# Two-layer decoder trunk on one core: the memory tokens are transposed once and kept in SBUF, instead of twice

## Chip, cores and metric

The kernel runs on one core of a Trainium2 chip. The metric is the device time of one execution in microseconds (us). PE is the matmul engine (PEld its weight loads), ACT the scalar engine, DVE the vector engine, SP the engine that issues most loads.

## What is computed

Two layers over 256 tokens of width 2048. In each layer a combined input projection gives the columns of the token mixer, of the queries into a memory of 256 tokens, and of the gates; the memory tokens are normalised with the layer's own weights and projected to keys and values:

```python
for i in range(DEPTH):                       # DEPTH = 2
    h = _rms_norm(x, pre_norm[i])
    proj = h @ w_in[i]
    ...
    mem_n = _rms_norm(mem, mem_norm[i])
    cross_out = _memory_cross_attention(q_mem, mem_n, w_kv_mem[i])
    branch = jnp.concatenate([tok_out, cross_out], axis=-1) * jax.nn.silu(gate)
    y = branch @ w_out[i]
    x = x + _rms_norm(y, post_norm[i])
```

`mem` is the same in both layers; only `mem_norm[i]` differs. Layer 0 mixes tokens by a short convolution, layer 1 by differential attention.

## The kernel before

**Precision by splitting.** Each fp32 operand is split into a high half (rounded to the type that PE multiplies in one pass) and a low half (the rest). ACT makes the high half, DVE the low half, and PE adds up the products of halves that matter.

**Weights.** SP loads the weights in units of 512 KB into a ring of four slots (`raw_ring`). ACT converts a unit to its high half (`high`, line 588), DVE subtracts to get the low half (`low`, line 794), PE uses both. SP loads the next unit into a slot when DVE has split the one in it. So up to four units stand split ahead of PE.

**Groups.** A *column group* makes 256 output columns, transposed, from four units: per unit eight pairs of matmuls, one of 512 columns (line 340, high weights on both halves of the activations) and one of 256 (line 341, low weights on high activations). A *row group* makes 512 output columns in token order from eight units (lines 367 to 369). After a column group ACT copies the small terms out of PSUM (line 595) and DVE adds them to the rest (line 801).

**Memory tokens.** They arrive in token order in `stage_area` (`mem_raw`). The projections need them transposed, in `memT_split` (`XB`), and scaled by the layer's norm weights `normT`. A *step* `turn(n)` makes PE transpose two blocks of 128 columns for both token tiles: four transposes of 128x128 (line 384) into one PSUM bank, of four that take turns. ACT writes the scaled high half (two instructions, line 645), DVE the low half (two, line 822). Eight steps make the whole memory.

- Layer 0 does this at the start (steps 0 to 7), between the first units of its key projection: steps 0 to 3, unit 0, steps 4 and 5, unit 1, steps 6 and 7, unit 2.
- Layer 1 needs other scales. So the eight steps are made again, as `N_MEM1`, once layer 0's keys and values are done with `XB`: four behind the first memory-query group (`G_QM0`, PE), four behind the second (`G_QM0 + 1`); next come the first gate group (`G_XG0`) and the cross scores (line 392).

The order on each engine is that of the code; engines meet at semaphores (`tr_done`, `tr_hi`, `tr_lo`: a step is transposed, high, low). On PE:

```python
column_group(G_QM0, U_QM0, 1, XA, x_steps=N_X)
for n in range(4):
    turn(N_MEM1 + n, mem_raw)
column_group(G_QM0 + 1, U_QM0 + B_UNITS, 0, XA)
for n in range(4, 8):
    turn(N_MEM1 + n, mem_raw)
column_group(G_XG0, U_XG0, 1, XA)
```

Of the kernel before, what the change touches and what calls it, by code (L numbers as in the profile page):

```python
# [7 lines left out]
D_MODEL, SEQ, MEM_LEN, DEPTH = 2048, 256, 256, 2  # L8
# [5 lines left out]
P = 128  # L14
KT = D_MODEL // P
# [38 lines left out]


STEPS = KT // 2
N_MEM0, N_X, N_MEM1, N_H1 = 0, STEPS, 2 * STEPS, 3 * STEPS


def columns_before(G, row_groups):  # L60
# [21 lines left out]
def build(nc, x_in, mem_in, positions, pre_norm, post_norm, mem_norm, w_in, w_kv_mem, w_out,  # L82
# [4 lines left out]
    def sb(name, shape, dt=f32):  # L87
        return nc.alloc_sbuf_tensor(name, shape, dt).ap()

    XA = sb("hT_split", [P, KT, 2 * SEQ], f32r)
    XC = sb("branchT_split", [P, KT, 2 * SEQ], f32r)
    xb_at = -(-nc.sbuf_base // 32) * 32
    XB = sb("memT_split", [P, KT, 2 * MEM_LEN], f32r)

# [76 lines left out]
    def sem(name):  # L173
        return nc.alloc_semaphore(name)
# [11 lines left out]
    y_squared, y_taken = sem("y_squared"), sem("y_taken")  # L186
    ident_step, const_ready = sem("ident_step"), sem("const_ready")
    tr_done, tr_hi, tr_lo = sem("tr_done"), sem("tr_hi"), sem("tr_lo")
    norm_turned, norm_ready = sem("norm_turned"), sem("norm_ready")
    diag_ready, row_done, row_copied = sem("diag_ready"), sem("row_done"), sem("row_copied")  # L190
    xs_ready = sem("xs_ready")
# [124 lines left out]
    def _(pe):  # L316
# [58 lines left out]
        def turn(n, src, ready=None):  # L375

            if n >= 4:
                pe.wait_ge(tr_lo, n - 3)
            if ready:
                ready()  # L380
            for k in range(2):
                kt = 2 * (n % STEPS) + k
                for t in range(TT):
                    last = nc.tensor.transpose(ps[:, 4 + n % 4, 256 * k + P * t:256 * k + P * (t + 1)],  # L384
                                               src[:, t, P * kt:P * (kt + 1)], ident)
            last.then_inc(tr_done, 1)
# [64 lines left out]
        row_group(G_VM0, U_VM0, 0, XB, in_order,  # L451
                  at={4: turns_of(N_X, range(4), xres, x_ready), 6: turns_of(N_X, range(4, 8), xres)})
        column_group(G_QM0, U_QM0, 1, XA, x_steps=N_X)
        for n in range(4):
            turn(N_MEM1 + n, mem_raw)
        column_group(G_QM0 + 1, U_QM0 + B_UNITS, 0, XA)
        for n in range(4, 8):
            turn(N_MEM1 + n, mem_raw)
        column_group(G_XG0, U_XG0, 1, XA)
        pe.wait_ge(bank_free, G_QM0 + 2)  # L460
        pe.wait_ge(tr_lo, N_MEM1 + STEPS)
        cross_scores(0)
        column_group(G_XG0 + 1, U_XG0 + B_UNITS, 0, XA)
        cross_turn(0)
# [20 lines left out]
            row_group(G_OUT0 + g, U_OUT0 + A_UNITS * g, (G_OUT0 + g) % 2, XC, OUT_ORDER,  # L485
                      before=branch_wait({0: PAIRS - 1, 5: PAIRS + 1}))
        y_wait(2)
        column_group(G_KM1, U_KM1, G_KM1 % 2, XB, x_steps=N_MEM1)
        y_wait(3)
        column_group(G_KM1 + 1, U_KM1 + B_UNITS, (G_KM1 + 1) % 2, XB)  # L490
        row_group(G_VM1, U_VM1, G_VM1 % 2, XB, in_order,
# [79 lines left out]
    def _(act):  # L571
# [32 lines left out]
        def column_group(G, u, s, at={}):  # L604
            ahead(u, B_UNITS, at)
            take_small(G, u, s)
# [33 lines left out]
        def turned(n, X, g0):  # L640
# [5 lines left out]
                           scale=gT[:, g0 + kt:g0 + kt + 1])  # L646
            last.then_inc(tr_hi, 1)

        def cross_exp(l):
            act.wait_ge(xmax_ready, l + 1)  # L650
            for g in range(2 * CROSS_HEADS):
                run(xprob[l][:, g, :], ps[:, 4 + g // 2, 256 * (g % 2):256 * (g % 2) + 256], ACT.Exp,
                    bias=xnegmax[:, g:g + 1], scale=X_SCALE, accum_out=xsum[:, g:g + 1]).then_inc(xexp_done, 1)
# [10 lines left out]
        for n in range(STEPS):  # L664
            turned(N_MEM0 + n, XB, 2 * KT)
            if n % 2:
                high(0, n // 2 + 1, n // 2)
        column_group(G_KM0, U_KM0, 0)
        for t in range(TT):
            if t == 1:  # L670
# [12 lines left out]
        act.wait_ge(tr_lo, N_X + STEPS)  # L683
        act.dma_start(xres, x_in[0].rearrange("(t p) d -> p t d", p=P)).then_inc(x_loaded, 16)
        column_group(G_QM0, U_QM0, 1)
        for n in range(4):
            turned(N_MEM1 + n, XB, 3 * KT)
        column_group(G_QM0 + 1, U_QM0 + B_UNITS, 0)
        for n in range(4, 8):
            turned(N_MEM1 + n, XB, 3 * KT)  # L690

        def tanh_of(G, src, dst):
            act.wait_ge(bank_free, G + 1)
# [91 lines left out]
    def _(dve):  # L785
# [31 lines left out]
        def turned(n, X, g0):  # L817
# [6 lines left out]
                                               MULT, SUB)  # L824
            last.then_inc(tr_lo, 1)

        def rsqrt(st, dst, total, count, eps=None):

            w = dst.shape[1]
            v, t, i = rs_v[:, 0:w], rs_t[:, 0:w], rs_i[:, 0:w].bitcast(i32)  # L830
            st.need()
            if eps is None:
                st.did(V_.tensor_scalar(v, total, 1.0 / count, RMS_EPS, MULT, ADD))
            else:
                st.did(V_.scalar_tensor_tensor(v, total, 1.0 / count, eps, MULT, ADD))
            st.need()
            st.did(V_.tensor_scalar(i, v.bitcast(i32), 1, None, ALU.logical_shift_right))
            st.need()
            st.did(V_.tensor_scalar(dst.bitcast(i32), i, -1.0, float(0x5f3759df), MULT, ADD))
            for _ in range(3):  # L840
                st.need()
                st.did(V_.tensor_tensor(t, dst, dst, MULT))
                st.need()
                st.did(V_.scalar_tensor_tensor(t, t, -0.5, v, MULT, MULT))
                st.need()
                st.did(V_.scalar_tensor_tensor(dst, t, 1.5, dst, ADD, MULT))
# [59 lines left out]
        row_group(U_VM0, at={0: take_row, 1: lambda: scale_x(2, xres), 4: steps_of(N_X, range(4), XA, 0),  # L906
                             6: steps_of(N_X, range(4, 8), XA, 0)})
        column_group(G_QM0, 2, U_QM0, 1, qmT[:, 0:2, :])
        for n in range(4):
            turned(N_MEM1 + n, XB, 3 * KT)  # L910
        column_group(G_QM0 + 1, 3, U_QM0 + B_UNITS, 0, qmT[:, 2:4, :])
        for n in range(4, 8):
            turned(N_MEM1 + n, XB, 3 * KT)
        dve.wait_ge(misc_loaded, 16 * 3)
        op(V_.memset(upad[:, :, 0:2], 0.0))
        op(V_.tensor_scalar(subg, subg_raw, 0.5 * (1.0 - LAMBDA_INIT), None, MULT))
# [294 lines left out]
```

## Time and profile before

| | |
|---|---|
| median of three runs | 978.69 us (978.06 to 979.05) |
| profiled execution, first to last instruction (span) | 976.1 us |
| what lies around the span, against the median | 2.6 us |
| PE busy | 951.2 us, 97% of the span |
| DVE, ACT busy | 636.7 us (65%), 469.7 us (48%) |
| granted TensorE clock, mean | 0.996 of full speed |

No own device time is listed for the profiled execution, only its span; so the span stands beside the median of the runs. A row of a timeline gives start, duration, engine, line, operation, what is written and read, shape and count; brackets at its end give the idle time of the engine before it and who ended it. Durations of neighbouring instructions overlap; a step from one to the next is read from their starts.

### The profile page before, as it was taken

What the parts mean: (1) busy time and instruction counts of PE and PEld (TensorE: products, weight loads), DVE (VectorE), ACT (ScalarE), POOL (GpSimd) and SP (SyncE); (2) the same over time, 40 slices, a digit from 0 to 9 for tenths busy, and PEclk for the clock granted to TensorE, in tenths of its full rate; (3) what the DMA queues carried; (4) which work ended last, traced back from release to release, by engine and by line L of the source; (5) the groups of instructions that cost most, each with busy time, mean ns of one, the idle gap of its engine ahead of it and who ended that gap; (6) DMA issues with size and microseconds to landing.
All of it is one profiled execution on the core that took longest, in us unless ns stands there. A gap on an engine that the chain in (4) does not pass through costs nothing.

```text
span 976.1 us, 14093 instructions
## 1 busy us (share of the span) xinstructions
PE 951.2 (97%) x5161; PEld 819.9 (84%) x5161; DVE 636.7 (65%) x894; ACT 469.7 (48%) x708; POOL 1.2 (0%) x9
## 2 busy tenths in 40 slices
PE   6999999999999999999999999999999999999995
PEld 5788888888888888888888888888888888888884
DVE  5776656666666666655685465467877878777555
ACT  5756544444444443444464455446445364454441
POOL 0000000000000000000000000000000000000000
PEclk9999999999999999999999999999999999999998
DMA  9665465566666555656567645565565555746552
GB/s 317 222 230 182 136 210 173 184 203 193 194 191 191 186 186 192 210 186 202 166 230 202 189 141 195 169 204 158 176 190 152 177 167 155 198 151 203 198 177 86
DMA packets 149689, 182.30 MB, mean 187 GB/s; under 512 B 8016, under 2 KB 118928, under 8 KB 148880
## 3 DMA queue, kind: packets, MB, share of 16 engines
q1 hardware_dynamic: 148704, 177.25, 57.7%
q10 hardware_dynamic: 944, 4.49, 1.3%
q8 instruction: 27, 0.44, 0.2%
q14 instruction: 14, 0.11, 0.0%
HBM read 176.48 MB, written 2.10 MB: 183 GB/s over the span
## 4 chain that ended last, share of the span: by engine, by line
PE 71%; DVE 14%; DMA 5%; issue 4%; ACT 3%; SPq 2%; DVEq 0%; ACTq 0%
PE psum L340 27%; PE psum L341 13%; PE psum L369 9%; PE psum L368 9%; PE psum L367 9%; DVE lo_ring L794 5%; DMA layer_area<-layer_area 5%; SPq L277 2%; ACT layer_area L758 2%; PE psum L384 1%; DVE layer_area L801 1%; ACT hi_ring L588 1%; DVE psum L1088 1%; DVE layer_area L1065 1%; DVE columns L1092 1%
## 5 line engine op out<-in xcount | busy, mean ns | idle before, releaser
L340 PE MATMUL psum<-hT_split,hi_ring 128*128 128x512 f32 x1600 | 560.1, 396 | 0.0
L794 DVE TENSOR_TENSOR lo_ring<-raw_ring,hi_ring 128x1024 fp32r<-128x1024 f32 x320 | 386.3, 1223 | 240.5 <-ACT hi_ring L588 237.6
L588 ACT ACTIVATE hi_ring<-raw_ring 128x1024 fp32r<-128x1024 f32 x320 | 337.5, 1062 | 403.4 <-PE psum L341 262.1
L341 PE MATMUL psum<-hT_split,lo_ring 128*128 128x256 f32 x1600 | 445.3, 278 | 0.0
L340 PEld LDWEIGHTS psum<-hT_split,hi_ring 128*128 128x128 f32 x1600 | 300.6, 188 | 68.3
L341 PEld LDWEIGHTS psum<-hT_split,lo_ring 128*128 128x128 f32 x1600 | 301.3, 188 | 0.3
L367 PE MATMUL psum<-hi_ring,branchT_split 128*128 128x512 f32 x256 | 100.0, 391 | 0.0
L369 PE MATMUL psum<-hi_ring,branchT_split 128*128 128x512 f32 x256 | 99.7, 390 | 0.0
L368 PE MATMUL psum<-lo_ring,branchT_split 128*128 128x512 f32 x256 | 99.7, 390 | 0.0
L368 PEld LDWEIGHTS psum<-lo_ring,branchT_split 128*128 128x128 f32 x256 | 48.1, 188 | 10.0
L367 PEld LDWEIGHTS psum<-hi_ring,branchT_split 128*128 128x128 f32 x256 | 48.1, 188 | 9.9
L369 PEld LDWEIGHTS psum<-hi_ring,branchT_split 128*128 128x128 f32 x256 | 48.1, 188 | 9.8
L340 PE MATMUL psum<-memT_split,hi_ring 128*128 128x512 f32 x128 | 45.4, 399 | 1.7 <-DVE lo_ring L794 1.7
L367 PE MATMUL psum<-hi_ring,hT_split 128*128 128x512 f32 x96 | 37.7, 393 | 0.0
L368 PE MATMUL psum<-lo_ring,hT_split 128*128 128x512 f32 x96 | 37.4, 390 | 0.0
L369 PE MATMUL psum<-hi_ring,hT_split 128*128 128x512 f32 x96 | 37.4, 390 | 0.0
L341 PE MATMUL psum<-memT_split,lo_ring 128*128 128x256 f32 x128 | 35.9, 280 | 0.0
L801 DVE TENSOR_TENSOR layer_area<-psum,small_terms 128x512 f32<-128x512 f32 x46 | 31.8, 691 | 3.3
L595 ACT ACTIVATE small_terms<-psum 128x512 f32<-128x512 f32 x54 | 31.6, 584 | 0.0
L340 PEld LDWEIGHTS psum<-memT_split,hi_ring 128*128 128x128 f32 x128 | 24.1, 188 | 7.9 <-issue 2.2
L367 PE MATMUL psum<-hi_ring,memT_split 128*128 128x512 f32 x64 | 25.4, 397 | 0.5 <-DVE lo_ring L794 0.5
L758 ACT ACTIVATE layer_area<-psum,columns 128x128 f32<-128x128 f32 (+1 forms) x48 | 19.4, 430 | 13.1 <-DVE columns L1094 13.1
(159 smaller groups left out, 650.7 us busy)
## 6 DMA issues: line engine op xcount, KB each, us to landing
raw_ring<-in_w_in_dram SPq DMA_DIRECT2D x224, 512.0 KB, 4.4
raw_ring<-in_w_out_dram SPq DMA_DIRECT2D x64, 512.0 KB, 4.8
raw_ring<-in_w_kv_mem_dram SPq DMA_DIRECT2D x32, 512.0 KB, 5.3
layer_area<-layer_area SPq DMA_DIRECT2D x48, 64.0 KB, 4.0
stage_area<-in_mem_dram SPq DMA_DIRECT2D x4, 512.0 KB, 7.5
x_residual<-in_x_dram SPq DMA_DIRECT2D x1, 2048.0 KB, 10.9
x_residual<-in_x_dram ACTq DMA_DIRECT2D x1, 2048.0 KB, 8.6
layer_area<-in_post_norm_dram ACTq DMA_DIRECT2D x2, 1024.0 KB, 6.2
```

The costliest lines, as they stand in the source:

```text
L277: sp.dma_start(dst[32 * b:32 * b + 32, :], src[o:o + 32, :]).then_inc(rot_loaded, 16)
L340: mm(o, hi[:, k, P * c:P * (c + 1)], X[:, kt, :], start=kt == 0, stop=False)
L341: last = mm(o[:, SEQ:], lo[:, k, P * c:P * (c + 1)], X[:, kt, 0:SEQ], start=False, stop=kt == KT - 1)
L367: mm(o, xl, hi[:, k, :], start=first, stop=False)
L368: mm(o, xh, lo[:, k, :], start=False, stop=False)
L369: last = mm(o, xh, hi[:, k, :], start=False, stop=final)
L384: last = nc.tensor.transpose(ps[:, 4 + n % 4, 256 * k + P * t:256 * k + P * (t + 1)], src[:, t, P * kt:P * (kt + 1)], ident)
L588: run(whi[:, slot, :], raw[:, slot, :], ACT.Copy).then_inc(hi_ready, 1)
L595: run(small, banks(s)[:, :, SEQ:], ACT.Copy).then_inc(small_copied, 1)
L758: run(prob[:, h, m, P * t:P * (1 + 2 * t)], (score0 if t == 0 else score1)[:, m, h, :], ACT.Exp, bias=xnegmax[:, i:i + 1], scale=D_SCALE, ...
L794: V_.tensor_tensor(wlo[:, slot, :], raw[:, slot, :], whi[:, slot, :].bitcast(f32), SUB)\
L801: V_.tensor_tensor(dst, banks(s)[:, :, 0:SEQ], small, ADD).then_inc(bank_free, 1)
```

## The change

PE transposes the memory once. At the start, when both halves of a step are made, ACT copies the step's bank, unscaled, into `memT_plain` (`keep`). This new array lies in the space of `branchT_split`, which is first written later. For layer 1, ACT and DVE make the halves from `memT_plain` (`scaled_again`) at the places where they did so from PSUM. PE's second eight steps are gone. A transpose that reuses a bank waits for the copy too (`mem_kept`).

```diff
-N_MEM0, N_X, N_MEM1, N_H1 = 0, STEPS, 2 * STEPS, 3 * STEPS
+N_MEM0, N_X, N_H1 = 0, STEPS, 2 * STEPS
...
+    xc_at = -(-nc.sbuf_base // 32) * 32
     XC = sb("branchT_split", [P, KT, 2 * SEQ], f32r)
+    memT = nc.alloc_sbuf_tensor_at("memT_plain", [P, KT, MEM_LEN], f32, offset=xc_at).ap()
...
# PE
             if n >= 4:
                 pe.wait_ge(tr_lo, n - 3)
+                if n < 4 + STEPS:
+                    pe.wait_ge(mem_kept, n - 3)
...
         column_group(G_QM0, U_QM0, 1, XA, x_steps=N_X)
-        for n in range(4):
-            turn(N_MEM1 + n, mem_raw)
         column_group(G_QM0 + 1, U_QM0 + B_UNITS, 0, XA)
-        for n in range(4, 8):
-            turn(N_MEM1 + n, mem_raw)
         column_group(G_XG0, U_XG0, 1, XA)
         pe.wait_ge(bank_free, G_QM0 + 2)
-        pe.wait_ge(tr_lo, N_MEM1 + STEPS)
         cross_scores(0)
...
-        column_group(G_KM1, U_KM1, G_KM1 % 2, XB, x_steps=N_MEM1)
+        pe.wait_ge(mem1_lo, STEPS)
+        column_group(G_KM1, U_KM1, G_KM1 % 2, XB)
...
# ACT
+        def keep(n):
+            act.wait_ge(tr_lo, n + 1)
+            run(memT[:, 2 * n:2 * n + 2, :], ps[:, 4 + n % 4, :].rearrange("p (k t) -> p k t", k=2), ACT.Copy)\
+                .then_inc(mem_kept, 1)
+        def scaled_again(steps):
+            for n in steps:
+                act.wait_ge(mem_kept, n + 1)
+                for kt in (2 * n, 2 * n + 1):
+                    last = run(XB[:, kt, 0:256], memT[:, kt, :], ACT.Copy, scale=gT[:, 3 * KT + kt:3 * KT + kt + 1])
+                last.then_inc(mem1_hi, 1)
...
         for n in range(STEPS):
             turned(N_MEM0 + n, XB, 2 * KT)
             if n % 2:
                 high(0, n // 2 + 1, n // 2)
+                keep(n - 1)
+                keep(n)
...
         column_group(G_QM0, U_QM0, 1)
-        for n in range(4):
-            turned(N_MEM1 + n, XB, 3 * KT)
+        scaled_again(range(4))
         column_group(G_QM0 + 1, U_QM0 + B_UNITS, 0)
-        for n in range(4, 8):
-            turned(N_MEM1 + n, XB, 3 * KT)
+        scaled_again(range(4, 8))
...
# DVE
+        def scaled_again(steps):
+            for n in steps:
+                dve.wait_ge(mem1_hi, n + 1)
+                for kt in (2 * n, 2 * n + 1):
+                    last = V_.scalar_tensor_tensor(XB[:, kt, 256:512], memT[:, kt, :],
+                                                   gT[:, 3 * KT + kt:3 * KT + kt + 1], XB[:, kt, 0:256].bitcast(f32),
+                                                   MULT, SUB)
+                last.then_inc(mem1_lo, 1)
...
         column_group(G_QM0, 2, U_QM0, 1, qmT[:, 0:2, :])
-        for n in range(4):
-            turned(N_MEM1 + n, XB, 3 * KT)
+        scaled_again(range(4))
         column_group(G_QM0 + 1, 3, U_QM0 + B_UNITS, 0, qmT[:, 2:4, :])
-        for n in range(4, 8):
-            turned(N_MEM1 + n, XB, 3 * KT)
+        scaled_again(range(4, 8))
```

How instructions move on ACT at the start, before (a row is a line of the code, an operation, what it writes and reads, its shape and a count; `hi_ring` is a weight conversion):

```order
L645 ACTIVATE memT_split<-psum,normT 128x256 x4
L588 ACTIVATE hi_ring<-raw_ring 128x1024
L645 ACTIVATE memT_split<-psum,normT 128x256 x4
L588 ACTIVATE hi_ring<-raw_ring 128x1024
L645 ACTIVATE memT_split<-psum,normT 128x256 x4
L588 ACTIVATE hi_ring<-raw_ring 128x1024
L645 ACTIVATE memT_split<-psum,normT 128x256 x4
L588 ACTIVATE hi_ring<-raw_ring 128x1024 x5
L595 ACTIVATE small_terms<-psum 128x512
```

and now:

```order
L647 ACTIVATE memT_split<-psum,normT 128x256 x4
L590 ACTIVATE hi_ring<-raw_ring 128x1024
L654 ACTIVATE memT_plain<-psum 128x512 x2
L647 ACTIVATE memT_split<-psum,normT 128x256 x4
L590 ACTIVATE hi_ring<-raw_ring 128x1024
L654 ACTIVATE memT_plain<-psum 128x512 x2
L647 ACTIVATE memT_split<-psum,normT 128x256 x4
L590 ACTIVATE hi_ring<-raw_ring 128x1024
L654 ACTIVATE memT_plain<-psum 128x512 x2
L647 ACTIVATE memT_split<-psum,normT 128x256 x4
L590 ACTIVATE hi_ring<-raw_ring 128x1024
L654 ACTIVATE memT_plain<-psum 128x512 x2
```

Two copies of 128x512 stand behind each of the first four weight conversions.

PE at the border of the two memory-query groups, before (line 384 is the transposes):

```order
L340 MATMUL psum<-hT_split,hi_ring 128x512
L341 MATMUL psum<-hT_split,lo_ring 128x256
L384 MATMUL psum<-ident,stage_area 128x128 x16
L340 MATMUL psum<-hT_split,hi_ring 128x512
L341 MATMUL psum<-hT_split,lo_ring 128x256
```

and now, with the semaphores that are waited for (the row that waits is the first of the second group):

```order
L344 MATMUL psum<-hT_split,hi_ring 128x512
L345 MATMUL psum<-hT_split,lo_ring 128x256
L344 MATMUL psum<-hT_split,hi_ring 128x512 [waits lo_ready,bank_free]
L345 MATMUL psum<-hT_split,lo_ring 128x256
L344 MATMUL psum<-hT_split,hi_ring 128x512
```

The 16 transposes are gone, and the second group's pairs follow the first group's directly. The same holds behind the second group.

ACT behind the first memory-query group, before:

```order
L588 ACTIVATE hi_ring<-raw_ring 128x1024 x4
L595 ACTIVATE small_terms<-psum 128x512
L645 ACTIVATE memT_split<-psum,normT 128x256 x8
L588 ACTIVATE hi_ring<-raw_ring 128x1024 x4
L595 ACTIVATE small_terms<-psum 128x512
```

and now:

```order
L590 ACTIVATE hi_ring<-raw_ring 128x1024 x4
L597 ACTIVATE small_terms<-psum 128x512
L662 ACTIVATE memT_split<-memT_plain,normT 128x256 x8
L590 ACTIVATE hi_ring<-raw_ring 128x1024 x4
L597 ACTIVATE small_terms<-psum 128x512
```

The eight scalings stay in their place and read SBUF; DVE's eight likewise.

## Rows read from the trace of the kernel before

**Rows 1.** The profile's page, busy time, share of the span and instructions of each engine.

```profile
PE 951.2 (97%) x5161; PEld 819.9 (84%) x5161; DVE 636.7 (65%) x894; ACT 469.7 (48%) x708; POOL 1.2 (0%) x9
```

**Rows 2.** Waits of PE, whole program, first and last of nine: us in total, times, longest.

```profile
PE psum L419 <- DMA cross_gate<-in_mem_norm_dram: 5.7, 1, 5.7
...
PE psum L384 <- DVE x_residual L904: 0.4, 1, 0.4
```

**Rows 3.** Timeline of PE's weight loads, around both batches of transposes: start, us.

```profile
75.78 1.79 PEld L384 LDWEIGHTS psum<-ident,stage_area 128*128 128x128 f32 x16
77.54 0.19 PEld L340 LDWEIGHTS psum<-hT_split,hi_ring 128*128 128x128 f32 x1
...
88.62 1.78 PEld L384 LDWEIGHTS psum<-ident,stage_area 128*128 128x128 f32 x16
90.38 0.19 PEld L340 LDWEIGHTS psum<-hT_split,hi_ring 128*128 128x128 f32 x1
```

**Rows 4.** PE's timeline, first query group (2nd, 32nd pair) and layer 1's keys (2nd, 64th).

```profile
64.95 0.40 PE L340 MATMUL psum<-hT_split,hi_ring 128*128 128x512 f32 x1
...
75.55 0.40 PE L340 MATMUL psum<-hT_split,hi_ring 128*128 128x512 f32 x1
...
474.97 0.40 PE L340 MATMUL psum<-memT_split,hi_ring 128*128 128x512 f32 x1
...
496.88 0.40 PE L340 MATMUL psum<-memT_split,hi_ring 128*128 128x512 f32 x1
```

**Rows 5.** Timelines of ACT and DVE behind the first query group.

```profile
77.12 0.58 ACT L595 ACTIVATE small_terms<-psum 128x512 f32<-128x512 f32 x1
77.60 3.02 ACT L645 ACTIVATE memT_split<-psum,normT 128x256 fp32r<-128x256 f32 x8
...
78.51 0.69 DVE L801 TENSOR_TENSOR qmT<-psum,small_terms 128x512 f32<-128x512 f32 x1
79.11 3.22 DVE L822 SCALAR_TENSOR_TENSOR memT_split<-psum,normT,memT_split 128x256 fp32r<-128x256 f32 x8
82.25 1.22 DVE L794 TENSOR_TENSOR lo_ring<-raw_ring,hi_ring 128x1024 fp32r<-128x1024 f32 x1
```

**Rows 6.** ACT's timeline, a scaled copy out of PSUM.

```profile
65.83 0.67 ACT L616 ACTIVATE vm<-psum,columns 128x512 f32<-128x512 f32 x1
```

**Rows 7.** ACT's timeline at the start.

```profile
9.63 1.57 ACT L645 ACTIVATE memT_split<-psum,normT 128x256 fp32r<-128x256 f32 x4
11.06 1.09 ACT L588 ACTIVATE hi_ring<-raw_ring 128x1024 fp32r<-128x1024 f32 x1
14.68 1.57 ACT L645 ACTIVATE memT_split<-psum,normT 128x256 fp32r<-128x256 f32 x4 [2.53 <-PE psum L384]
...
18.34 0.84 ACT L645 ACTIVATE memT_split<-psum,normT 128x256 fp32r<-128x256 f32 x2 [1.14 <-PE psum L384]
...
19.78 2.02 ACT L588 ACTIVATE hi_ring<-raw_ring 128x1024 fp32r<-128x1024 f32 x2
24.53 1.06 ACT L588 ACTIVATE hi_ring<-raw_ring 128x1024 fp32r<-128x1024 f32 x1 [2.73 <-DMA raw_ring<-in_w_kv_mem_dram]
...
34.31 3.88 ACT L588 ACTIVATE hi_ring<-raw_ring 128x1024 fp32r<-128x1024 f32 x4
```

**Rows 8.** DVE's timeline at the start.

```profile
8.13 1.66 DVE L822 SCALAR_TENSOR_TENSOR memT_split<-psum,normT,memT_split 128x256 fp32r<-128x256 f32 x4 [1.84 <-ACT memT_split L645]
...
12.49 1.21 DVE L794 TENSOR_TENSOR lo_ring<-raw_ring,hi_ring 128x1024 fp32r<-128x1024 f32 x1
15.55 1.66 DVE L822 SCALAR_TENSOR_TENSOR memT_split<-psum,normT,memT_split 128x256 fp32r<-128x256 f32 x4 [1.85 <-ACT memT_split L645]
```

**Rows 9.** PE's timeline at the start: first matmuls of units 1 and 3.

```profile
14.84 0.48 PE L340 MATMUL psum<-memT_split,hi_ring 128*128 128x512 f32 x1
...
22.26 0.47 PE L340 MATMUL psum<-memT_split,hi_ring 128*128 128x512 f32 x1 [0.60 <-DVE lo_ring L794]
```

**Rows 10.** The page's list of transfers: KB each, median us from issue to landing.

```profile
raw_ring<-in_w_kv_mem_dram SPq DMA_DIRECT2D x32, 512.0 KB, 5.3
```

More of the change, by code:

```diff
@@ L188, in build @@
     tr_done, tr_hi, tr_lo = sem("tr_done"), sem("tr_hi"), sem("tr_lo")
+    mem_kept, mem1_hi, mem1_lo = sem("mem_kept"), sem("mem1_hi"), sem("mem1_lo")
     norm_turned, norm_ready = sem("norm_turned"), sem("norm_ready")
```

## Prediction

> **What bounds the kernel now.** I read the page's busy times first: PE is busy 951.2 us, 97% of the span [rows 1]. So a change counts only if it takes work off PE or makes PE wait. The waits of PE on other engines' signals are nine rows, from 5.7 us at the start to 0.4 us; they add up to 14.6 us over the whole program [rows 2]. None of the nine stands in the stretch of the removed work, between the first query group and the cross scores. There PE's own stream sets the pace, and everything behind it follows PE.
>
> Then I read the timeline of that stretch on PE's weight loads, since each matmul here brings its own load and the two overlap. The first batch of 16 transposes begins with a load at 75.78 and the next group's first load is at 77.54: 1.76 us. The second goes from 88.62 to 90.38: 1.76 us again [rows 3]. That is 110 ns a transpose, though a transpose row alone says 273 ns; the overlap has to be read from starts, not from durations.
>
> The third view is PE's pace inside the column groups, from the starts of the 512-column matmuls [rows 4]. A pair (one matmul of 512 columns, one of 256) goes at two paces. The memory query's first group follows a row group with nothing between: from its 2nd pair at 64.95 to its 32nd at 75.55 are 30 steps, 353 ns each. The second group follows the transposes: from its first load at 77.54 to the load after its last at 88.62 [rows 3] are 32 steps, 346 ns each. Layer 1's key groups, behind a row group again, go from 474.97 to 496.88 in 62 steps: 353 ns, through the border between their two groups. So the slower pace starts behind a row group and stays as long as PE runs column pairs only; transposes end it.
>
> **The sum.** *Removed from PE:* 32 transposes with their loads, 2 x 1.76 = 3.52 us, all on the path. *Given back by PE:* with the transposes gone, the second query group and the first gate group run on behind the slow one. If they keep its pace they cost 64 pairs x (353.3 - 346.3) ns = 0.45 us. Both values are those just read, with one more digit. I take that they keep it, because layer 1's 64 pairs did. The ends are 0 (they run fast) and 0.67 (the cross scores at the end don't restore the pace either, and a third group of 32 pairs pays). Net: 3.52 - 0.45 = 3.07 us.
>
> *The second split, ACT and DVE.* As many instructions as before, in the same places, reading SBUF instead of PSUM: 16 on ACT (eight took 3.02 us) and 16 on DVE (eight took 3.22 us) [rows 5]. The cover is the ring of four converted units. ACT and DVE come to the split when PE has ended the group, so they stand where they stood, but PE comes 1.76 us earlier. The first weight unit behind the split was ready at 82.25 + 1.22 = 83.47 [rows 5]; PE now wants it at 75.78 + 32 x 0.3533 = 87.09. That leaves 3.6 us, and the second batch by the same count over 3. No row shows these two forms from SBUF. For ACT they lie between the 0.38 us step of the PSUM form and the 1.06 us of four times the columns from SBUF [rows 7]; I take 0.38, the row of the same size. At the upper end eight would take 8.5 us and PE would be about 1.5 us late, once. For DVE even 0.69 us, its add of twice the columns [rows 5], would fit in the 3.6 us. SP's loads wait for DVE's splits, so their requests leave as before. Cost taken: 0.
>
> *The eight copies at the start (ACT).* A copy reads 128x512 from PSUM. The same form, the copy of the small terms, starts at 77.12 and lets the next start at 77.60 [rows 5]: a step of 0.48 us, 3.84 us in all. The dearer end is 0.67 us, the scaled copy into vm [rows 6]. The copies stand behind each weight conversion, and each waits for DVE's low half. Round by round [rows 7, 8, 9]:
> - Round 1: copies at 9.63 and 10.11. The second needs DVE's first four, done at 8.13 + 1.66 = 9.79, so it waits for nothing. ACT's next four begin at 10.59 instead of 9.63 and the conversion of unit 1 at 12.02 instead of 11.06. DVE's low half of it then starts at about 13.2 instead of 12.49 and ends at 14.4. PE reads it at 14.84, after its transposes. Some 0.3 us are left.
> - Round 2: ACT idled 2.53 us for PE before 14.68; the copies end at about 13.9. Hidden.
> - Round 3: four scalings from 14.68 and the conversion free ACT at about 17.06. The second copy needs DVE's 15.55 + 1.66 = 17.21, and the pair ends at about 18.0. ACT waited for PE until 18.34. Hidden, 0.3 left.
> - Round 4: the copies fall between the two conversions from 19.78, so unit 4 is converted 0.96 us later and split by about 24.1; PE gets to it at 22.26 + 8 x 0.346 = 25.0. ACT's next work waited for a load until 24.53, with 2.73 us idle, and swallows the rest. SP's request for the load released by that split leaves 0.9 us later, near 24; its unit is converted from 34.31 on. Such a load lands after 5.3 us at the median [rows 10], so it is there in time.
>
> PE's own new waits, that the copy has freed the bank, are met at 10.7 for transposes that PE issues just before unit 1 at 14.84, and likewise in the next round; behind them on PE's queue stands unit 1. So the copies cost 0 in my sum. Ends: with 0.67 us copies rounds 1 and 3 overrun by some 0.1 us each; I allow 0.7 us in all, since no row shows what the new handoffs between ACT and DVE add. The later request could also make room for the load before it, for which ACT waits, and give back 0.2 us.
>
> *Layer 1's keys* wait for a count that DVE reaches near 94 us, instead of one of the same age: 0.
>
> **A rule against it.** ACT has gaps of 2.53, 1.14 and 2.73 us where the copies stand [rows 7], so the row prices them at nothing. The Trainium skill, page "VectorE: DVE Perf Modes", section "Rules for kernel authors", says of elementwise work on a matmul's output to accept PSUM as the source or to copy it to SBUF first if many operations follow. Here four operations follow each copy. By that rule the copies are a loss, and counted in full they make rival 2 of this change; the trace speaks for the gaps.
>
> **Forecast.** Median shown minus 3.07: 978.69 - 3.07 = **975.6 us**. The profiled execution has a span of 976.1, which would become 973.0; the 2.6 us between span and median stay.
>
> **Rivals.**
> 1. *The pace recovers.* Without the transposes the next groups run fast all the same: 978.69 - 3.52 = 975.2. Against it stands layer 1's run of 64 slow pairs [rows 4]. Chance 0.20.
> 2. *The copies come onto the path.* If ACT's order makes the start a chain, PE waits for unit 1 to unit 4's splits. With part of it (0.5 to 1.1 us) the time is 976.1 to 976.7: chance 0.12, since the slack in rounds 1 and 3 is only 0.3. With all 3.84 us it is 978.69 - 3.07 + 3.84 = 979.5: chance 0.06.
> 3. *Slower: ACT and DVE alternate.* Each round's second copy waits for DVE, DVE's next four wait for ACT behind the copies, and no round catches up. Each of four rounds then adds two copies, 0.96, and half of DVE's four, 0.83 [rows 8]: 7.2 us, giving 982.8. It makes the kernel slower once PE loses over 3.07 + 1.96 = 5.0 us between 11 and 25 us. PE's transposes, which ACT waits for in rounds 2 and 3, speak against it [rows 7]. Chance 0.04.
> 4. *The change doesn't do what it says.* PE is spared the transposes, but waits at the same place for the weight splits, because ACT and DVE still do the split there: about 978.7. The 3.6 us of cover speak against it. Chance 0.06.
>
> **How the numbers follow.** The forecast itself has 0.52. About 0.2% (1.96 us) is what a measurement of this kernel can tell from no change. The forecast, rival 1 and the small part of rival 2 lie below 976.73: faster 0.84. Rival 2 in full and rival 4 lie within 0.2%: 0.12. Rival 3: slower 0.04. The range goes from rival 1 less the 0.2 us of the load and some 0.4 us of spread between runs, 974.6, to the upper end of rival 2's part with 0.2 us of spread, 976.9. It leaves out rivals 2 in full, 3 and 4.
>
> **What would show it.** PE's timeline goes from the first query group to the second without a gap or transposes; the pairs of the second query group and of the first gate group (the one before the cross scores) step at 353 ns (346: rival 1). The cross scores start 3.07 us earlier against the start of the first query group. PE starts units 1 and 3 at 14.84 and 22.26 as before; a wait there for the low half is rival 2 or 3. ACT idles less before 14.68, 18.34 and 24.53, by about 0.96 us each. A wait of PE for a low half between 87 and 99 us would be rival 4. I am wrong if the stretch from 64 us to the cross scores shrinks by less than 2.8 us, or if PE reaches its first query group over 0.7 us later.

## The result, and the profile after

| | before | changed |
|---|---|---|
| median of 8 runs each, us | 979.03 (978.06 to 984.93) | 975.47 (972.80 to 978.68) |
| profiled execution, us | span 976.1 | 974.76, span 972.8 |
| ratio | | 0.9946 [0.9923, 0.9970] |

The change made the kernel faster, by 0.5% (0.3 to 0.8%). The changed median is within 0.2 us of the forecast 975.6. But set against the 978.69 us that the forecast starts from, the ratio gives 978.69 x 0.9946 = 973.4 us, and that is below the range (974.6 to 976.9): the change takes off about 5 us, not 3. The interval of the ratio, 2.9 to 7.5 us on that scale, just holds 3.07, so this comparison alone doesn't exclude it. By the means of the run times the gain is 4.7 us here and 4.3 and 5.4 in two repeats below, with standard errors of 1.1, 0.6 and 0.7 us (worked out from the run times); together they leave 3.07 little room. The two profiled executions differ by 3.3 us only. The rest lies in runs of the kernel before like 983.54 and 984.93, which belong to its normal times, as the experiments show.

First the page's busy times of the changed kernel, as [rows 1]: PE has 32 instructions less and is busy 2.7 us less; ACT is busy 4.7 us more.

```profile
PE 948.5 (98%) x5129; PEld 816.6 (84%) x5129; DVE 636.9 (65%) x894; ACT 474.4 (49%) x716; POOL 1.2 (0%) x9
```

PE's timeline at the border of the two memory-query groups (line 344 is the 512-column matmul, 345 the other), as the first part of [rows 4]. The rows are the 2nd pair of the first group, its last, and the first two of the second group.

```profile
65.05 0.40 PE L344 MATMUL psum<-hT_split,hi_ring 128*128 128x512 f32 x1
...
75.65 0.40 PE L344 MATMUL psum<-hT_split,hi_ring 128*128 128x512 f32 x1
75.88 0.28 PE L345 MATMUL psum<-hT_split,lo_ring 128*128 128x256 f32 x1
76.00 0.40 PE L344 MATMUL psum<-hT_split,hi_ring 128*128 128x512 f32 x1
76.24 0.28 PE L345 MATMUL psum<-hT_split,lo_ring 128*128 128x256 f32 x1
76.36 0.40 PE L344 MATMUL psum<-hT_split,hi_ring 128*128 128x512 f32 x1
```

From 65.05 to 75.65 are 30 steps of 353 ns, and the step over the border is 0.35 us too: no gap, no transposes, no return to the quicker pace.

PE's weight loads, from the last pair ahead of the cross scores (line 398) to the first of the mixer's loop (line 407 is the 16 transposes of the cross probabilities):

```profile
98.14 0.19 PEld L344 LDWEIGHTS psum<-hT_split,hi_ring 128*128 128x128 f32 x1
98.26 0.19 PEld L345 LDWEIGHTS psum<-hT_split,lo_ring 128*128 128x128 f32 x1
98.50 0.53 PEld L398 LDWEIGHTS psum<-kmT,qmT 128*128 128x128 f32 x3
...
102.31 0.19 PEld L344 LDWEIGHTS psum<-hT_split,hi_ring 128*128 128x128 f32 x1
...
112.91 0.19 PEld L344 LDWEIGHTS psum<-hT_split,hi_ring 128*128 128x128 f32 x1
113.03 0.19 PEld L345 LDWEIGHTS psum<-hT_split,lo_ring 128*128 128x128 f32 x1
113.26 1.79 PEld L407 LDWEIGHTS psum<-ident,stage_area 128*128 128x128 f32 x16
115.02 0.19 PEld L344 LDWEIGHTS psum<-hT_split,hi_ring 128*128 128x128 f32 x1
```

The second gate group, behind the scores, goes from its 2nd pair at 102.31 to its 32nd at 112.91: 353 ns again. So the scores didn't restore the pace and a third group paid. In the trace of before, PE's weight loads of the scores (line 392) and the loop's first load (line 340) are:

```profile
101.46 3.33 PEld L392 LDWEIGHTS psum<-kmT,qmT 128*128 128x128 f32 x16
...
117.77 0.19 PEld L340 LDWEIGHTS psum<-hT_split,hi_ring 128*128 128x128 f32 x1
```

PE began its first query group at 64.71, before at 64.61. From there to the scores the stretch shrank from 36.85 to 33.79 us: 3.06. The loop's first load is at 115.02 instead of 117.77. That is 2.75 us gained: 3.52 removed, less 96 x 7.0 ns = 0.67, less the 0.10 by which PE was late at its first query group.

ACT's timeline at the start (line 647 the scalings, 590 the conversions, 654 the new copies), as [rows 7]:

```profile
9.62 1.08 ACT L654 ACTIVATE memT_plain<-psum 128x512 f32<-128x512 f32 x2
10.57 1.59 ACT L647 ACTIVATE memT_split<-psum,normT 128x256 fp32r<-128x256 f32 x4
12.00 1.11 ACT L590 ACTIVATE hi_ring<-raw_ring 128x1024 fp32r<-128x1024 f32 x1
12.96 1.13 ACT L654 ACTIVATE memT_plain<-psum 128x512 f32<-128x512 f32 x2
14.67 1.57 ACT L647 ACTIVATE memT_split<-psum,normT 128x256 fp32r<-128x256 f32 x4 [0.58 <-PE psum L390]
...
17.06 1.11 ACT L654 ACTIVATE memT_plain<-psum 128x512 f32<-128x512 f32 x2
18.31 1.57 ACT L647 ACTIVATE memT_split<-psum,normT 128x256 fp32r<-128x256 f32 x4
...
24.63 1.06 ACT L590 ACTIVATE hi_ring<-raw_ring 128x1024 fp32r<-128x1024 f32 x1 [1.89 <-DMA raw_ring<-in_w_kv_mem_dram]
```

DVE's low half of unit 1 (line 810), as the second of [rows 8]:

```profile
13.15 1.23 DVE L810 TENSOR_TENSOR lo_ring<-raw_ring,hi_ring 128x1024 fp32r<-128x1024 f32 x1
```

PE's first matmuls of units 1 and 3, as [rows 9]:

```profile
14.82 0.47 PE L344 MATMUL psum<-memT_split,hi_ring 128*128 128x512 f32 x1
...
22.23 0.47 PE L344 MATMUL psum<-memT_split,hi_ring 128*128 128x512 f32 x1 [0.59 <-DVE lo_ring L810]
```

The copies went into ACT's gaps: 2.53 us of idle time shrank to 0.58 (two pairs of copies lie ahead of it), 1.14 to nothing, 2.73 to 1.89. Unit 1 is split at 13.15 + 1.23 = 14.38, before PE comes at 14.82. PE starts both units where it started them before.

The second split, timelines of ACT and DVE, as [rows 5]:

```profile
77.70 3.30 ACT L662 ACTIVATE memT_split<-memT_plain,normT 128x256 fp32r<-128x256 f32 x8
```

```profile
79.22 3.25 DVE L848 SCALAR_TENSOR_TENSOR memT_split<-memT_plain,normT,memT_split 128x256 fp32r<-128x256 f32 x8
82.39 2.35 DVE L810 TENSOR_TENSOR lo_ring<-raw_ring,hi_ring 128x1024 fp32r<-128x1024 f32 x2
```

Eight took 3.30 us on ACT for 3.02 from PSUM, and 3.25 for 3.22 on DVE. The Trainium skill, page "VectorE: DVE Perf Modes", section "Specifications", says that VectorE sits closer to SBUF and ScalarE closer to PSUM: for ACT the trace agrees (35 ns an instruction), for DVE it shows no gain from SBUF. PE's waits, as [rows 2], still nine, 14.0 us in all, none between 64 and 115 us:

```profile
PE psum L425 <- DMA cross_gate<-in_mem_norm_dram: 5.7, 1, 5.7
...
PE psum L344 <- DVE lo_ring L810: 1.7, 2, 1.1
...
PE psum L390 <- DVE x_residual L930: 0.4, 1, 0.4
```

From the loop on the two traces run alike: the loop takes 266.33 us in both, layer 1's mixer comes 2.75 us earlier, the last matmul 3.3 us earlier. PE's first matmul of the changed kernel's loop, and the first behind it:

```profile
115.04 0.47 PE L344 MATMUL psum<-hT_split,hi_ring 128*128 128x512 f32 x1
...
381.37 0.81 PE L415 MATMUL psum<-stage_area,vm 128*128 128x256 f32 x3
```

So the first theory, **A**, was: the profiles show all of it, some 3 us, and the rest is spread. The rival **B**: the copies or the second split cost or give something that one profile hides. Then came **C**: the kernel before has a second pace in its longest stretch, the loop.

### The profile page after: what moved, and what is told of

Its sections match the earlier page's. It is cut to its first block, busy times and chain, and to the rows that moved or that the text cites. A ratio compares the mean times of both kernels' runs of the same rounds, so it can differ in the third digit from the quotient of the medians.

```text
span 972.8 us, 14040 instructions
## 1 busy us (share of the span) xinstructions
PE 948.5 (98%) x5129; PEld 816.6 (84%) x5129; DVE 636.9 (65%) x894; ACT 474.4 (49%) x716; POOL 1.2 (0%) x9
## 4 chain that ended last, share of the span: by engine, by line
PE 76%; DVE 12%; DMA 4%; issue 3%; ACT 3%; SPq 2%; DVEq 0%; ACTq 0%
PE psum L344 30%; PE psum L345 15%; PE psum L373 9%; PE psum L371 9%; PE psum L372 9%; DVE lo_ring L810 4%; DMA layer_area<-layer_area 4%; ACT layer_area L774 2%; SPq L281 2%; DVE layer_area L817 1%; PE psum L390 1%; ACT hi_ring L590 1%; PE psum L415 1%; PE psum L398 1%; DVE psum L1112 1%
```

## Experiments

### The change again, and the copies alone

The first kernel is the changed one, unedited. The second is the kernel before with the eight copies and their waits; PE's second transposes and the split from PSUM stay.

> The changed kernel unchanged, to see what is steady in its gain. Theory A (the gain is the stretch up to the cross scores alone, some 2.8 us; what lies beyond it is the spread between executions in layer 1): PE again enters the convolution loop 2.7 to 2.8 us earlier than before, and the median of the new runs is 974.5 to 977.5 us against 978 to 980 us of before, with a spread of some us between runs of both. Theory B (the change also shortens layer 1, because its transfers now meet the weight loads at other moments): the median is 972 to 974.5 us, steadily, and the trace has layer 1's head pairs at least 1.5 us shorter than before.

```diff
+                if n < 4 + STEPS:
+                    pe.wait_ge(mem_kept, n - 3)
...
+                keep(n - 1)
+                keep(n)
```

> The kernel before, with the eight copies and their waits added and nothing removed; the second transposes stay. It prices the copies alone. Theory A (hidden): PE starts units 1 and 3 and its first memory-query group within 0.3 us of before; time equal to before within 0.1%. Rival (the copies cost part of the gain): the first query group starts 0.5 to 3.8 us later.

The change again: 975.29 us (974.10 to 977.46, 12 runs) against 978.30 (976.38 to 984.81, 29 runs of before), ratio 0.9958 [0.9935, 0.9981]. PE's first matmul of the loop starts at 115.05 in its trace, for 115.04 in the first. Theory B, as the expectation words it (layer 1 gets shorter too), wanted 972 to 974.5 us and isn't borne out; the trace's span is 3.0 us shorter than before's, and 2.75 of it is gained by the start of the loop. Copies alone: 979.16 (977.89 to 984.56), ratio 1.0003 [0.9979, 1.0028]. ACT's timeline there:

```profile
9.57 1.08 ACT L656 ACTIVATE memT_plain<-psum 128x512 f32<-128x512 f32 x2
10.53 1.59 ACT L650 ACTIVATE memT_split<-psum,normT 128x256 fp32r<-128x256 f32 x4
```

The copies stand as in the changed kernel, and no loss is to be seen in the time; the interval would still allow 0.28%. In its trace PE reaches the first query group at 65.06, 0.45 us later than before and not within the 0.3 us that were expected. There the first unit ran slowly, which the traces of kernels without copies show too (last section); so the copies aren't shown as the cause. Three of its 12 runs lie above 982 us, so the copies alone don't take the long runs away. What struck was the 29 runs of before: 19 between 976.38 and 979.41, none from there up to 981.8, and 10 from 981.84 to 984.81.

### Without layer 1's exchange of halves

Layer 1 exchanges halves of its queries and keys through 48 transfers of 64 KB. These kernels leave the exchange out, and DVE multiplies the array as it is. That takes away loads whose timing differs from run to run.

```diff
-            swap_halves(p * 3 + G_PAIR, qT, qrot)
...
-            dve.wait_ge(rot_loaded, loads)
-            st.did(V_.tensor_tensor(two(rot), two(rot), sin2, MULT))
+            dve.wait_ge(bank_free, loads)
+            st.did(V_.tensor_tensor(two(rot), two(t), sin2, MULT))
```

> The kernel before, without layer 1's exchange of halves of queries and keys by DMA: DVE multiplies the unexchanged array by the sines instead, so the rotation is left out. It takes away the 48 SBUF-to-SBUF transfers that stand in SP's queue between weight loads. If these make the spread between executions (theory A), the runs of this kernel agree within 0.5 us, at 973 to 978 us, and PE's waits before the head scores nearly vanish. If the spread is elsewhere, it stays at several us.

> The changed kernel with the same part left out (the exchange of halves). Theory A: it is 2.7 to 2.9 us faster than the kernel before without the exchange, run against run, with little spread. Theory B: the difference between these two is larger than 4 us, or falls under 2 us because the part of the gain that lies in layer 1's transfers is gone.

Before, so edited: 974.31 us, in two groups with nothing between: six runs from 970.86 to 972.60 (mean 971.9) and six from 976.02 to 977.49 (mean 977.0), 5.1 apart. Changed, so edited: 968.71, six runs within 1.5 us. Against the lower group the change gives 971.9 - 968.8 = 3.1 us, theory A's size; against all twelve 5.6. So the two groups belong to the kernel before, and the exchange doesn't make them. It seems to make part of the spread inside a group: the lower group spans 1.7 us here and 3.0 with the exchange. The agreement within 0.5 us that was expected without it is not there.

### Looking for the second group in a trace

The kernel before, unedited, and its version without the exchange, one profiled execution of each.

> The kernel before again, one look. Its times fall into two clumps, 976.4 to 979.4 and 981.8 to 984.8 us. Theory C (the upper clump is layer 0's mixer loop at PE's slower pace: 768 pairs x 7 ns = 5.4 us): if this execution is of the upper clump, its loop's pairs step at 353 ns and the loop takes 271.5 us instead of 266.3, all other stretches being as before. Rival (the upper clump is a stall elsewhere, in layer 1 or at the start): the loop takes 266.3 us in either clump.

> The kernel before without the exchange of halves again, one look, since half its executions lie in an upper clump (976 to 977.5 against 971 to 972.6 us). The same as for the look at the kernel before: by theory C an execution near 977 us shows the mixer loop at 353 ns a pair, one near 972 us at 346.5 ns.

The first fell into the upper group: 983.54 us. Busy times in the 260 us of the loop's inside (columns: stretch, sum, then busy time and count of PE, PEld, DVE, ACT, POOL, granted clock, DMA share, GB/s), first of the first profile of before, then of this one:

```profile
120.00:380.00 260.00, 260.00 (x1503) 227.34 (x1502) 164.49 (x187) 115.84 (x127) 0.00 (x0) 1.00 0.61 192
```

```profile
120.00:380.00 260.00, 260.00 (x1474) 225.42 (x1473) 162.20 (x184) 112.44 (x124) 0.00 (x0) 1.00 0.60 187
```

PE is busy throughout and the clock is granted in full in both, yet 29 matmuls fewer fit in. PE's timelines from the loop's first pair to the matmul behind its last; of the first profile of before:

```profile
117.80 0.47 PE L340 MATMUL psum<-hT_split,hi_ring 128*128 128x512 f32 x1
...
384.13 1.24 PE L409 MATMUL psum<-stage_area,vm 128*128 128x256 f32 x5
```

and of the second:

```profile
119.42 0.48 PE L340 MATMUL psum<-hT_split,hi_ring 128*128 128x512 f32 x1
...
390.85 0.38 PE L409 MATMUL psum<-stage_area,vm 128*128 128x256 f32 x1
```

768 pairs take 266.33 us (346.8 ns each) in the one, 271.43 (353.4) in the other: 5.10 us. The other stretches of the second trace agree with the first's, but for 1.6 us of start ahead of the loop and 1.2 us of fewer waits in layer 1. So this long run is the loop at the slower pace, the pace of [rows 4], as theory C wanted; a second long run, below, shows the same. The kernel without the exchange gave 972.35 us and a loop of 266.33: the lower group. In all 17 profiles the loop is at the slower pace in these two long runs and at the quicker one in the 15 others. The mean granted clock doesn't tell the groups apart: it is 0.996 or 0.997 in every run above 981 us, and in all but one below.

### What decides the loop's pace

Four kernels put idle transposes of the identity (never read) into the changed kernel: 16 ahead of each of the two groups that had the removed batches; 4 ahead of the first memory-query group and of layer 1's two slow stretches; 16 ahead of the second gate group; and one instead of the four.

```diff
+            for _ in range(breaks):
+                nc.tensor.transpose(banks(s)[:, 0, 0:P], ident, ident)
```

> The changed kernel with 2 x 16 transposes of the identity put back on PE at the two borders where the removed ones stood; ACT and DVE do nothing more for them. Theory A says PE alone carried the gain: the stretch from the first query group to the mixer loop is as long as before, 53.2 us against 50.3. Theory C adds that the transposes bring the fast pace back before the mixer loop and with it the lottery at its entry: a fourth to a half of the runs lie in an upper clump 5 to 6 us higher (about 983), as in the kernel before, while the changed kernel had none in 20 runs. Rival (the upper clump comes from the second split's reading of PSUM, or from its turned tokens): no upper clump here, all runs at 976 to 980 us.

> The changed kernel with four transposes of the identity (0.44 us) ahead of each of the three column groups that directly follow a row group: the first memory-query group of each layer and layer 1's keys. If transposes restore PE's fast pace, 128 pairs in layer 0 and 128 in layer 1 step at 346.5 instead of 353.3 ns: 1.74 us less for 1.3 us of transposes, 0.4 us net, and the mixer loop's entry is again from the fast pace, so that the upper clump may come back (theory C). If the pace does not depend on what stands before, these groups stay at 353 ns and the kernel is 1.3 us slower.

> The changed kernel with 16 transposes of the identity (1.76 us) ahead of its second gate group, so that PE is at the fast pace when it comes to the 16 transposes ahead of the mixer loop; in the changed kernel it comes there at the slow pace, and the loop is fast in all 20 runs. Theory C (from the fast pace the loop's entry is a lottery, from the slow pace it is fast): some of the runs lie 5 us above the rest, which are at 976 to 978 us. Rival (the pace ahead of the entry doesn't matter): all runs within 976 to 979 us.

> The changed kernel with one transpose of the identity ahead of each of the three column groups behind row groups (four of them restored the pace in one of three places). If one restores it in all three: 256 pairs x 6.9 ns = 1.8 us less for 0.3 us, 973 to 975 us in the lower clump. If in none: within 0.5 us of the changed kernel, 974 to 977.5 us. The entry of the mixer loop from the fast pace may bring the upper clump back, near 980 us.

- *32 idle ones:* 978.47 us (977.12 to 979.52), beside 979.76 for before, of whose 23 runs 11 lay above 981. All the 3 us are lost again, since PE spends the time as before:

```profile
75.74 1.78 PEld L333 LDWEIGHTS psum<-ident 128*128 128x128 f32 x16
77.50 0.19 PEld L346 LDWEIGHTS psum<-hT_split,hi_ring 128*128 128x128 f32 x1
```

  The groups behind them are quick again, and the loop too. No run of 12 is in an upper group, though theory C expected one once the quicker pace was back.
- *Fours:* 979.80 us, five runs from 972.70 to 975.65 and seven from 979.74 to 982.45. In its profile (981.76) the first query groups stayed slow, the scores restored the quicker pace, and the loop fell to the slower one all the same (271.44 us for its 768 pairs):

```profile
120.00:380.00 260.00, 260.00 (x1474) 225.40 (x1473) 162.01 (x183) 113.18 (x125) 0.00 (x0) 1.00 0.60 187
```

- *Second gate group:* 976.94 us (974.51 to 978.79), no gap among the times. The quicker pace ahead of the loop, restored here, doesn't bring the upper group back.
- *Single ones:* 975.74 us (972.58 to 977.09), ratio 0.9953 [0.9934, 0.9973]. In the profile all three groups from 65.5 to 98.9 ran at 347 ns, and layer 1's second slow stretch as well; its first stayed slow. The time is that of the changed kernel.

Then real transposes of the memory tokens, put back into the changed kernel at their old places but never read; the same without their waits; and with the waits but of the identity.

```diff
+        def turn_unread(n):
+            pe.wait_ge(tr_lo, N_X + 4 + n % 4)
...
+                    nc.tensor.transpose(ps[:, 4 + n % 4, 256 * k + P * t:256 * k + P * (t + 1)],
+                                        mem_raw[:, t, P * kt:P * (kt + 1)], ident)
```

> The changed kernel with the 32 removed transposes put back as they were, of the memory tokens and behind waits that are met, into the same banks; nobody reads them. ACT and DVE go on splitting from SBUF. It tells apart why the kernel before has an upper clump (23 of 60 runs) and the one with 32 transposes of the identity has none (0 of 12). Theory D (it is PE's own stream at these borders): a fourth to a half of the runs lie 5 us above the rest, as in the kernel before; the lower ones are at 977 to 980 us. Theory E (it is the second split's reading of PSUM behind the transposes): no upper clump, all runs at 977 to 980 us.

> The changed kernel with the 32 transposes of the memory tokens put back unread, without the waits on the step semaphore (which are met anyway). If the waits bring the slow loop about: no run of 12 in the upper clump, all at 976 to 980 us. If the transposes themselves do (their source or banks): three to six of 12 lie at 981.5 to 986 us, as with the waits.

> The changed kernel with 32 transposes of the identity in place of the memory tokens, with the same waits and into the same banks as the removed ones. If the waits (or the banks) bring the slow loop about: three to six of 12 runs in the upper clump. If the source does: none.

| put back into the changed kernel | median, us | runs above 981, of 12 | ratio |
|---|---|---|---|
| real transposes, with waits | 979.10 | 4 (981.82 to 986.49) | 1.0010 [0.9986, 1.0035] |
| real transposes, no waits | 979.37 | 4 (982.17 to 984.29) | 0.9983 [0.9957, 1.0009] |
| identity, with waits | 978.53 | 0 | 0.9962 [0.9939, 0.9986] |
| identity, no waits (above) | 978.47 | 0 | 0.9979 [0.9960, 0.9999] |

All four put 32 transposes back. With real tokens 8 of 24 runs lie above 981 us, with the identity 0 of 24 (the highest is at 980.83). The waits are not needed for an upper group, since the second kernel has one without them. Waits and banks don't suffice, since the third has both and none. The split's reading from PSUM isn't needed either, as it is gone in all four. That the data decide, or what goes with reading them, is as far as these runs go, and it isn't the whole: the kernel with fours has an upper group without the real transposes. Three limits: only the second and third kernel of the table ran on the same chip, 4 of 12 against 0 of 12; no long run of the first two was profiled, so that their loops were slow is taken from the times; and 981 us is a line drawn by hand.

### The change and the single transposes, side by side

> The changed kernel once more, on the same chip as the others. From 20 runs without one in the upper clump: again none of 12, all at 972.5 to 979 us, median near 975.5; two or more in the upper clump would say that the change does not remove it.

> The changed kernel with one transpose of the identity ahead of each of the three column groups behind row groups. In one profile it restored the fast pace in two of the three, 0.7 us in layer 0 and 0.33 in layer 1. So it should be 0.5 to 1.0 us under the changed kernel on the same chip, median against median, if its own upper clump stays away; within 0.3 us if the pace behind a single break varies between executions.

Change: 976.11 us (974.53 to 979.60), ratio 0.9949 [0.9925, 0.9973]. Single transposes: 975.15 (973.58 to 976.63), 0.9940 [0.9916, 0.9964]. The intervals overlap, so that second kernel is no shown gain over the change. In this profile its first three groups stayed at the slower pace; only layer 1's second stretch was quick.

All runs of before in five comparisons:

| comparison | runs up to 981 us, mean | runs above, mean |
|---|---|---|
| first result | 6, 978.8 | 2, 984.2 |
| change again, copies alone, no exchange | 19, 977.6 | 10, 983.4 |
| idle transposes | 12, 978.3 | 11, 983.2 |
| single, second gate group, real | 20, 978.1 | 9, 982.9 |
| last four kernels | 13, 978.4 | 22, 984.0 |

54 of 124 lie in the upper group, some 5 us up. The comparisons ran on different chips, and the share goes from 2 of 8 to 22 of 35; what sets it isn't known. In the last comparison the line at 981 is least sharp, with runs at 980.64, 981.46, 981.67 and 981.84. Of the changed kernel's 32 runs at most two (978.68 and 979.60) are where a slow loop would put them, 5.1 us above the lowest of their comparison.

## Why the prediction was wrong

- *Removed, 3.52 us:* right. The first batch's place shows it (no gap between 75.65 and 76.36), and the idle transposes, put back, bring the time up by the same 3 us.
- *Given back by PE, 0.45:* right up to the scores, where the stretch had shrunk by 3.06 us. But the third group, behind the scores, kept the slow pace too: 0.67, the far end.
- *Copies at the start, 0:* right. ACT's four scalings came at 10.57 (10.59 forecast), the conversion of unit 1 at 12.00 (12.02), the low half at 14.38 (14.4). PE's first query group came 0.1 us later, inside the ends. Counted in full they would have cost 3.84: the gaps decided.
- *Second split, 0:* right. PE waits for nothing there.
- *Sum:* 3.07 forecast; 3.06 up to the scores and 2.75 up to the loop in the first pair of traces, and 3.1 between the lower group without the exchange and the changed kernel likewise edited.
- *The step that failed* is in the forecast: "The profiled execution has a span of 976.1, which would become 973.0; the 2.6 us between span and median stay." One execution and three runs were taken to stand for the kernel, and the range allowed 0.4 us for spread between runs. All of them lay in the lower group. 44% of all runs of the kernel before are in the upper one, where the profiled run spent 5.1 us more in the loop, and the change nearly ended that. So the loop's pace, which has no term in the sum, was worth 1.4 to 3.5 us in the means. In the first comparison the means differ by 4.7 us: 2/8 x 5.4 = 1.4 from the upper group, 3.4 from the lower. With 10 of 29 in the upper group, those of the second differ by 4.3: 10/29 x 5.8 = 2.0 and 2.3. In the last, with 22 of 35, by 5.4: 3.5 and 1.9. The lower groups' 3.4, 2.3 and 1.9 lie on both sides of 3.07; the spread inside a group hides what of the difference is real. That the total came out near 5 us depends on how many of the runs of before were long.
- *The rule that hid it:* "So the slower pace starts behind a row group and stays as long as PE runs column pairs only; transposes end it." The second profile of before shows the slower pace beginning directly behind 16 transposes, after a quick group, and staying for 768 pairs. And four transposes of the identity ahead of the first query group left it slow. The pace was priced for 64 pairs, with 96 as the far end; the loop has 768, and at 6.6 ns each it was the dearest place for it. None of the rivals had it.

What stays open: how the loop's pace is chosen, and so why the change spares the kernel the slower one. The runs show only this much: with real transposes at the old places long runs are back, and for that neither the waits nor the split's reading from PSUM is needed.

## What to carry to other kernels

Before a median and one profile stand for a kernel, look at the single run times: two groups some 0.5% apart can be a property of the kernel, and a change can move the share of each. Where a trace shows two paces for the same instructions, price the change of pace for every long stretch that runs them, not only for those next to the edit. Work that the bound engine repeats is worth a copy on another engine where that engine's timeline has a gap at that place for it, and the gaps tell this better than the sum of the copies.

## What was not expected of the hardware

- *Two paces of one stream.* Pairs of a 512- and a 256-column matmul with their loads go at 346.8 or 353.4 ns with the clock granted at 1.00 in both. Each lasts through whole stretches, up to the loop's 768 pairs, and changes only at their borders. The Trainium skill, page "TensorE: Matmul & The Clock Gate", section "Back-to-back issue gap", gives N / 2.4 + 2.5 ns for an isolated matmul at the upper level of 2.4 GHz; an estimate from it is 325 ns for the pair. For a stream of loads and matmuls the same section gives about 131 ns a matmul at 512 columns. Here a pair's 512-column matmul alone takes 0.23 to 0.24 us to the next start (75.65 to 75.88, 76.00 to 76.24 above). So the trace shows neither figure, and the section has no second pace at one clock.
- *A single transpose can change it.* Layer 1's second slow stretch is at 347 ns in all three traces with one or four transposes of the identity ahead of it, and at 353 in the 14 others. It isn't a rule: one transpose ahead of the first query group took three groups to 347 ns in one execution and left them at 353 in another. The cross scores likewise restored the quicker pace in two of the six traces in which PE came to them at the slower one and a gate group followed directly.
- *A slow first unit.* In 11 of the 17 profiles, of kernels of both kinds, the first pairs of unit 0 step at 0.64 us instead of 0.35. PE's timeline in the second repeat of the change:

```profile
12.01 0.63 PE L344 MATMUL psum<-memT_split,hi_ring 128*128 128x512 f32 x1
12.65 0.63 PE L344 MATMUL psum<-memT_split,hi_ring 128*128 128x512 f32 x1
...
15.85 0.40 PE L344 MATMUL psum<-memT_split,hi_ring 128*128 128x512 f32 x1
```

  768 columns in 0.64 us are 1.2 a nanosecond, which would fit the lower level of 1.2 GHz. But the granted clock of 11.30 to 15.50 is shown as 1.00, so that the clock was low is not shown. From the start of unit 0 to that of unit 1 this trace takes 2.1 us more than the first repeat, and 1.2 are left at the loop's start (116.21 for 115.05), since later waits take up the rest. So it makes some of the spread inside the groups.
